# Gate columns moved into the first value products, and their chain into token columns during head 0

**Profile.** How to read it: one execution, slowest core, us unless ns; L and a number is a source line. 1 busy time by engine, 2 the same in 40 slices (tenths; PEclk the granted TensorE clock), 3 DMA queues, 4 the chain that set the end, 5 groups by cost and what they waited for, 6 DMA issues and landing times.

```text
span 806.1 us, 17200 instructions; the slowest of 8 cores (797.9 to 806.1 us)
## 1 busy us (share of the span) xinstructions
PE 744.1 (92%) x5500; PEld 704.7 (87%) x5500; DVE 540.6 (67%) x1027; ACT 430.5 (53%) x889; POOL 393.2 (49%) x376
## 2 busy tenths in 40 slices
PE   3788999778999999999999999999898978999995
PEld 3688989768999899999899889989898958999994
DVE  3477836896135567546854586457566788999996
ACT  4577745242437465645656365547444425666653
POOL 0025345868831343233350355034454557887873
PEclk9679999899999999999999999999999969999998
DMA  8996344325563943444473534342456444888850
GB/s 239 294 241 224 112 124 153 109 107 178 162 123 115 77 159 93 144 71 114 134 129 86 126 105 111 101 117 94 157 140 223 135 183 171 264 277 260 277 191 28
DMA packets 37848, 123.93 MB, mean 154 GB/s; under 512 B 4496, under 2 KB 8752, under 8 KB 37760
## 3 DMA queue, kind: packets, MB, share of 16 engines
q1 hardware_dynamic: 37168, 120.83, 51.9%
q0 software_dynamic: 528, 1.97, 1.0%
q10 hardware_dynamic: 64, 0.03, 0.0%
HBM read 122.25 MB, written 0.56 MB: 152 GB/s over the span
## 4 chain that ended last, share of the span: by engine, by line
PE 58%; DVE 17%; issue 12%; DMA 4%; POOL 4%; ACT 3%; DVEq 1%; SPq 0%; ACTq 0%; POOLq 0%
PE ps L517 16%; PE ps L519 15%; PE ps L518 15%; DMA w_raw<-in_wts 4%; PE ps L672 4%; POOL w_lo L1663 3%; DVE f_lo L1142 3%; DVE cv_a L1582 2%; ACT w_hi L837 1%; PE ps L683 1%; DVE cv_b L1582 1%; DVE w_lo L1142 1%; PE ps L587 1%; PE ps L656 1%; PE ps L684 1%
## 5 line engine op out<-in xcount | busy, mean ns | idle before, releaser
L1663 POOL TENSOR_TENSOR w_lo<-w_raw,w_hi 128x256 fp32r<-128x256 f32 x284 | 260.1, 948 | 264.3 <-ACT w_hi L837 264.0
L517 PE MATMUL ps<-h_hi,w_hi 128*128 128x256 f32 (+2 forms) x664 | 212.2, 320 | 11.3 <-POOL w_lo L1663 11.0
L518 PE MATMUL ps<-h_lo,w_hi 128*128 128x256 f32 (+2 forms) x664 | 207.2, 312 | 0.0
L519 PE MATMUL ps<-h_hi,w_lo 128*128 128x256 f32 (+2 forms) x664 | 207.1, 312 | 0.0
L517 PEld LDWEIGHTS ps<-h_hi,w_hi 128*128 128x128 f32 x664 | 129.6, 195 | 18.6 <-issue 12.1
L837 ACT CAST w_hi<-w_raw 128x1024 fp32r<-128x1024 f32 x113 | 117.5, 1046 | 41.0 <-DMA w_raw<-in_wts 28.3
L519 PEld LDWEIGHTS ps<-h_hi,w_lo 128*128 128x128 f32 x664 | 129.2, 195 | 6.3
L518 PEld LDWEIGHTS ps<-h_lo,w_hi 128*128 128x128 f32 x664 | 129.2, 195 | 6.2
L517 PE MATMUL ps<-w_hi,h_hi 128*128 128x256 f32 x320 | 90.4, 283 | 0.0
L1142 DVE TENSOR_TENSOR w_lo<-w_raw,w_hi 128x1024 fp32r<-128x1024 f32 x42 | 55.9, 1333 | 51.0 <-ACT w_hi L837 49.8
L519 PE MATMUL ps<-w_hi,h_lo 128*128 128x256 f32 x320 | 89.9, 281 | 0.0
(11 more groups left out here) (264 smaller groups left out, 1695.1 us busy)
## 6 DMA issues: line engine op xcount, KB each, us to landing
w_raw<-in_wts SPq DMA_DIRECT2D x179, 512.0 KB, 4.8
f_raw<-in_wts SPq DMA_DIRECT2D x32, 512.0 KB, 4.9
x_in<-in_x SPq DMA_DIRECT2D x4, 512.0 KB, 8.6
x_in<-in_x SPq DMA_DIRECT2D x1, 2048.0 KB, 13.8
m_bc<-m_rows SPq DMA_DIRECT2D x16, 128.0 KB, 10.3
a_bc<-a_rows SPq DMA_DIRECT2D x16, 128.0 KB, 13.6
x_in<-in_ctx SPq DMA_DIRECT2D x1, 1024.0 KB, 6.3
x_win<-in_x POOLq DMA_DIRECT2D x1, 1024.0 KB, 10.4
```

The lines of the kernel that those rows point to most:

```text
L517: mm(dst, s_hi, m_hi, start=first, stop=False)
L518: mm(dst, s_hi, m_lo, start=False, stop=False)
L519: return mm(dst, s_lo, m_hi, start=False, stop=last)
L1663: ins = gp.tensor_tensor(slots(n)[1][:, part], raw(n)[:, part], slots(n)[0][:, part].bitcast(F32), ALU.subtract)
```

**Starting point.**

| | us |
|---|---|
| median of 3 runs | 807.06 |
| the profiled execution, its own time | 807.65 |
| its span, slowest core | 806.1 (cores: 797.9 to 806.1) |
| TensorE busy | 744.1 (92%) |
| VectorE busy | 540.6 (67%) |
| ScalarE busy | 430.5 (53%) |
| GpSimd busy | 393.2 (49%) |

**Computes.**

```python
p = h @ w_in                                   # h: modulated RMSNorm of the tokens
q, k = silu(conv1d_w3(p[q and k columns]));  v = p[v columns]
g = p[..., OFF_G:OFF_O] + gate_b               # 32 gate columns: (i, f) x 2 directions x 8 heads
ig, lf = (g[0], g[2]), (log_sigmoid(g[1]), log_sigmoid(g[3]))
# per head and direction, b = running sum of lf in scan order:
dmat = b[:, None] - b[None, :] + ig[None, :]   # masked to the past
m_t = max(b + m, dmat.max(-1)); w = exp(dmat - m_t)
h = (a_inter * (C q) + (q k^T * w) v) / max(|den|, exp(-m_t))
```

**Change tried.** Order: the head list starts with the value products of heads 0 and 1. The gate tile stands behind their two weight tiles in the load order, and its 32 used columns are put beside the 256 value columns in own buffers (vg_hi, vg_lo), so that each of the ten value parts is 24 matmuls of 288 columns instead of 256. The gate projection ahead of channel step 4 is gone, and with it `gate_rows` and its advances.

Gate chain: the gates now stand in token columns ([128 tokens, 2 kinds x 2 directions x 8 heads x 10 chunks], 160 columns a kind). ScalarE copies them out with each value part. Prefix sums become two triangular matmuls, one matmul of ones with a scan of 159 over chunks; the peak is reduced on VectorE, turned, reduced and spread again by TensorE. Only the window's rows are still made as [64, 256] rows. The chain's pieces hang on parts of head 0: masks at the fifth value part, gate values and logs at the tenth, `gate_sums` and `gate_peak` at k's second part, `turn_peak` and `window_maxima` at its third, `spread_peak`, `window_rows`, `gate_arguments` at q, `turn_rows` (now four transposes), `gate_columns` and `weighted_values(0)` at o. "turn 0" stands behind the first k part of head 1, "outer 0" behind its third, the outputs behind q, "turn_h 0" behind the first k part of head 2. The row broadcast of head 0 moves behind the load of the third k tile.

`by_pool` keeps its rule of two in three from GATES_AT on; the tile numbers behind it are one lower, and the bounds name v instead of k.

```diff
@@ head_items
+        values = [("v", part) for part in range(PARTS["v"])]
...
-        if g % 2 == 0:
-            order += [("v", part) for part in range(PARTS["v"])]
+        if g == 0:
+            order = values + order
+        elif g % 2 == 0:
+            order += values
...
+STEPS = {0: {}, 1: {("k", 0): ("turn -1",), ("k", 2): ("outer -1",), ("q", 0): ("out0 -1", "out1 -1", "norm -1")},
+         2: {("k", 0): ("turn_h -2",), **EVEN}}
...
-        if j == GATES_AT:
-            add("gates", entries=3)
...
+            if (kind, g) == ("v", 0):
+                add("gates", entries=0)
...
+LOAD_SUMS.update({TILE["q", 1]: [], TILE["q", 2]: [], TILE["o", 0]: [0, 1], TILE["k", 1]: [2, 3, 4], TILE["o", 1]: [5]})
+WITH_GATES = (TILE["v", 0], TILE["v", 0] + 1, TILE["gates"])
+BROADCAST[TILE["k", 2]] = 0
...
@@ by_pool
-    if TILE["c", GATES_AT] <= n < TILE["k", 0]:
+    if TILE["c", GATES_AT] <= n < TILE["v", 0]:
         return n % 3 != 0
...
@@ TensorE
-                if j == GATES_AT:
-                    for part in range(3):
...
-                        project("gates", pair(h_hi, h_lo, sl), sl.stop - sl.start, part=part)
...
+            def gate_sums():
+                pe.wait_ge(logs_ready, 1)
+                for q in range(2):
+                    for b in range(NB):
+                        nc.tensor.transpose(ps[0:64, B_S, (NB * q + b) * P:(NB * q + b + 1) * P], pad[:, q, b, :], ident[:, :])
+                half = H * NCH
+                mm(ps[:, B_G, 0:2 * half], ones[:, :], g_sum, start=True, stop=False)
+                for d, tri in enumerate((behind, ahead)):
+                    ins = mm(ps[:, B_G, d * half:(d + 1) * half], tri, g_l[:, d * half:(d + 1) * half], start=False, stop=d == 1)
+                ins.then_inc(row_sums, 1)
...
             def turn_rows():
-                pe.wait_ge(row_fac, 3)
-                blocks = [g_e[:, c * P:(c + 1) * P] for c in range(NCH)]
-                blocks += [w[:, c * P:(c + 1) * P] for w in (w_i, w_em) for c in range(NB)]
+                pe.wait_ge(row_fac, 2)
+                blocks = [w[:, c * P:(c + 1) * P] for w in (w_i, w_em) for c in range(NB)]
...
                     weights(n)
                     weights(n + 1)
+                    if g == 0:
+                        weights(TILE["gates"])
...
+                        two = [w[:, n % WS:n % WS + 2, k, :] for w in (w_hi, w_lo)] if g else [vg_hi[:, k, :], vg_lo[:, k, :]]
+                        ins = products(bank(e, 2 * P if g else 2 * P + 32), ([h[:, k, c0:c0 + P] for h in (h_hi, h_lo)], two),
...
+                if (kind, g, part) == ("v", 0, 5):
+                    turn_masks()
+                if (kind, g) == ("k", 0) and part:
+                    {1: gate_sums, 2: turn_peak}[part]()
+                elif (kind, g) in (("q", 0), ("o", 0)):
+                    {"q": spread_peak, "o": turn_rows}[kind]()
...
@@ ScalarE
-                    if (j, c) == (GATES_AT + 1, "c"):
-                        act.wait_ge(row_abs, 1)
-                        fn(g_e[:, :], g_e[:, :], ACT.Exp).then_inc(row_exp, 1)
...
+            def gate_logs():
+                act.wait_ge(row_abs, 1)
+                fn(g_e, g_e, ACT.Exp).then_inc(row_exp, 1)
+                act.wait_ge(row_exp, 1)
+                fn(g_s, g_e, ACT.Ln, bias=1.0).then_inc(row_ln, 1)
+                fn(g_u, g_e, ACT.Identity, bias=1.0).then_inc(row_ln, 1)
+
+            def window_rows():
+                act.wait_ge(row_args, 1)
+                fn(w_a, w_m, ACT.Exp, scale=-1.0, bias=mb[:, 0:1]).then_inc(row_fac, 1)
+                fn(w_em, w_em, ACT.Exp, scale=-1.0).then_inc(row_fac, 1)
...
                 elif kind == "q":
+                    if g == 0:
+                        window_rows()
                     act.wait_ge(full, e + 1)
...
+                    if g == 0:
+                        act.wait_ge(row_args, 2)
+                        fn(g_e, g_e, ACT.Exp).then_inc(row_fac, 1)
...
+                        if g == 0:
+                            hi_split(TILE["gates"] + AHEAD)
+                            gate_logs()
...
@@ VectorE (gate_rows and its advances are removed)
-                advance(rows, 1)
...
-                advance(rows, 3)
-            advance(rows, 100)
...
+                    else:
+                        gate_values()
+                if (kind, g, part) == ("v", 0, 4):
+                    gate_masks()
+                if (kind, g, part) == ("k", 0, 1):
+                    gate_peak()
+                if (kind, g, part) == ("k", 0, 2):
+                    window_maxima()
+                if (kind, g) == ("q", 0):
+                    gate_arguments()
+                if (kind, g) == ("o", 0):
+                    gate_columns()
+                    weighted_values(0)
                 if kind == "k" and part == 2:
...
@@ GpSimd
-                    pool.wait_ge(full, ENTRY["gates"] + 3)
-                    gp.dma_start(g_keep[:, :], keep_d).then_inc(rows_in, 16)
-                    gp.dma_start(w_keep[:, :], kwin_d).then_inc(rows_in, 16)
-                    make(gp.memset(g_one[:, :], 1.0))
...
+            pool.wait_ge(full, ENTRY["wc", KT - 1] + 1)
+            make(gp.memset(keep_rows, 0.0))
+            for d in range(2):
+                gp.dma_start(keep_rows[32 * d:32 * d + NCH], keep_d[32 * d:32 * d + 1, :].rearrange(
+                    "o (c p) -> (o c) p", p=P)).then_inc(rows_in, 16)
+            gp.dma_start(gate_b, gb_d).then_inc(rows_in, 16)
+            gp.dma_start(w_keep, kwin_d).then_inc(rows_in, 16)
...
@@ SyncE
-                if n == TILE["q", 1]:
-                    broadcast_rows(0)
...
-                    sp.dma_start(gbias[:, :], gb_d).then_inc(par_in, 16)
```

More of the change, by code:

```diff
@@ L134, in steps_behind @@
 def steps_behind(kind, g, part):
-    names = [s.split() for s in (ODD if g % 2 else EVEN).get((kind, part), ())]
+    names = [s.split() for s in STEPS.get(g, ODD if g % 2 else EVEN).get((kind, part), ())]
     return [(name, g + int(back)) for name, back in names if g + int(back) >= 0]
@@ L435, in raw, with gates_raw @@
             return f_raw[:, b - RAW - 1] if b > RAW else w_raw[:, b]
+        def gates_raw(n):
+            return raw(n).rearrange("p k (q r) -> p k q r", r=32)[:, :, :, 0:H] if n == TILE["gates"] else raw(n)
         def loaded(n):
@@ L1031, in _ @@
                         need(act, vw_ready, 2 * g)
+                    if part == 0 and g == 0:
+                        act.wait_ge(*drained(ENTRY["wc", KT - 1]))
+                    if g == 0:
+                        src = ps[:, e % RING, 2 * P:2 * P + 32].rearrange("p (q d h) -> p q d h", d=2, h=H)
+                        for d in range(2):
+                            slot = (7 - part if part < NL else 17 - part, part if part >= NL else (part - 2) % NL)[d]
+                            nc.scalar.copy(gates[:, :, d, :, slot], src[:, :, d, :])
                     nc.scalar.copy(v_tok[:, part, :, 0:P],
@@ L1251, in advance @@
-            def advance(rows, n):
-                for _ in range(n):
-                    next(rows, None)
-            rows = iter(())
-            def start_rows():
-                for part in range(3):
-                    dve.wait_ge(*drained(ENTRY["gates"] + part))
-                dve.wait_ge(rows_in, 32)
-                chain.step(vec.tensor_scalar(g_f[:, :], g_f[:, :], gbias[:, 1:2], None, ALU.add))
-                vec.scalar_tensor_tensor(out=g_e[:, :], in0=g_f[:, :], scalar=-1.0, in1=g_f[:, :],
-                                         op0=ALU.mult, op1=ALU.min).then_inc(row_abs, 1)
-                yield
-                dve.wait_ge(row_exp, 1)
-                dve.wait_ge(consts, N_CONSTS)
-                yield from gate_rows()
+            by_slot = [a.rearrange("p (d h c) -> p d h c", d=2, h=H) for a in (g_e, g_s, g_keep)]
@@ new lines, in gate_masks @@
+            def gate_masks():
+                dve.wait_ge(rows_in, 64)
+                dve.wait_ge(consts, N_CONSTS)
+                for q in range(2):
+                    vec.tensor_scalar(gate_b_diag[:, 64 * q:64 * q + 64], ident[0:64, 0:64], gate_b[:, q:q + 1], None,
+                                      ALU.mult).then_inc(gate_b_ready, 1)
+                chain.step(vec.tensor_scalar(behind, late[:, :], 1.0, None, ALU.min))
+                chain.step(vec.tensor_scalar(ahead, early[:, :], 1.0, None, ALU.min))
+                dve.wait_ge(masks_turned, 1)
+                chain.step(vec.tensor_copy(keep_tok, ps[:, B_T, 0:64].rearrange("p (d r) -> p d r", r=32)[:, :, 0:NCH]))
+                chain.step(vec.tensor_copy(gate_b_bc, ps[:, B_T, 64:64 + P].rearrange("p (q d r) -> p q d r", q=2, r=32)[
+                    :, :, :, 0:H]))
+                for d, at, chunks in SEGMENTS:
+                    n = at.stop - at.start
+                    chain.step(vec.tensor_copy(by_slot[2][:, d, :, at],
+                                               keep_tok[:, d, chunks].unsqueeze(1).broadcast_to([P, H, n])))
```

(1 more changed line is left out.)

253 lines of the change are left out of this document (137 added, 116 removed).

**Outcome.** Change in run time: -1.5%.

| | before | after |
|---|---|---|
| time, median | 806.94 us (4 runs, 806.72 to 808.30) | **794.94 us** (4 runs, 794.12 to 796.18) |
| ratio, 95% interval | | 0.9849 [0.9832, 0.9866] |
| the profiled execution, its own time | 807.65 | 795.17 |
| span, slowest core (all eight) | 806.1 (797.9 to 806.1) | 793.6 (785.5 to 793.6) |

12.0 us were won; 14.4 were forecast (792.6, range 777 to 803).

The account below looks back on a forecast made before the run. TensorE was taken to bound the whole kernel, with VectorE's gate row work slower from convolution to merge. Removing 34.8 us and adding 20.4 nets 14.4 us won: 792.6 us, range 777 to 803 (own waits' bounds 783 to 802).

Parts of the forecast that it names:

- the stretch between: Fifth channel tile to merge end: 21.2 us lost to waits and half clock, all counted won less 1.5 us.
- VectorE's row work the cause: Convolution and merge: VectorE's gate chain in channel rows makes weight residuals late; TensorE stands still 14.0 us.
- wait for the gate logs: Behind two k parts in head 0: logs ready at V + 9.5, asked for at V + 11.2, so hidden.
- wait at the turn of k: Before head 0's first k transposes: TensorE waits 9.0 us for VectorE's k product, bounds 5 and 13.
- half clock behind the waits: After the waits at the first value product and first k turn: 3.0 us in all, bounds 0 and 5.
- A wait at the sums: Sign of a wrong forecast, at head 0's gate sums: ScalarE's table load or its order costed too low.
- V + 36.6: Time k is ready in head 0, 36.6 us after V, the end of the value products.
- the second cover: Head 0's row broadcasts: TensorE uses what VectorE makes of them only at V + 54, so lateness costs nothing.
- A: Rival: head 0's waits vanish as the chain hides; 29.2 us won, 777.9 us; chance 20%.
- B: Rival: GpSimd stays the bound in convolution and merge through VectorE's two-input operations; 807.6 us, no change; chance 7%.
- C: Rival: VectorE's head 0 chain slowed 1.9 times beside GpSimd; 814.6 us, slower, deciding from factor 1.6; chance 8%.
- D: Rival: the change does less than it says, for the residuals' share; held true of that half, no time given.

Follow-up runs that it names:

- all_by_pool: Changed kernel with GpSimd making all three of three weight residuals from the fifth channel tile to the merge stage's end; 799.67 us, a lower-clock execution included.
- half_share: Changed kernel with GpSimd making one of two weight residuals, not two of three, from the fifth channel tile to the merge stage's end; 794.21 us.
- late_exp: Changed kernel with ScalarE's Exp behind the tanhs, and VectorE's gate-column copies and weighted values behind the k and q products; 791.74 us.

**Why the prediction was right, and where it missed.**

**Removed, 34.8 forecast, 33.1 measured.** The gate projection's 14.1 and the transposes' 1.0 us are gone as worked out. Of the stretch between, 101.2 became 83.2: 18.0 us, and 19.7 were counted. This is the term that was sized too large. The 28 tiles took 3.2 us more than their pace alone, and 1.5 were allowed: three residuals are still late by 1.7 in all, the tiles run at 2.90 and 2.87 us where 2.885 and 2.835 were taken (some 0.7), and 0.8 stand in no row of the waits. The cause was told too simply. "VectorE's row work the cause" holds for 14.8 of the 18 us, and 3.0 came down ScalarE's queue; and "GpSimd slows with it" was one way of the two by which a late weight came about, the other being VectorE's queue. The sum did not suffer, as the change removes all of it.

**Added, 20.4 forecast, 20.8 measured:**

| term | forecast | measured |
|---|---|---|
| 32 columns more in ten parts | 3.5 | 3.55 (3.18 against 2.825 a part) |
| small products | 2.1 | 2.7 (between regular parts: 0.57, 1.23, 0.02, 0.44, 0.47) |
| wait at the gate tile | 2.4 | 1.95 |
| wait for the gate logs | 0 | 0.5 |
| wait for the window rows | 0.4 | 0 |
| wait at the turn of k | 9.0 | 8.3 |
| half clock behind the waits | 3.0 | 3.8 (first value part 1.6; turn, scores and next part 2.2) |

33.1 - 20.8 = 12.3 us; the two profiled executions differ by 12.5. A wait at the sums is what the forecast named as a sign that ScalarE's table load or its order was costed too low. The wait came, but from VectorE: its steps of 160 columns behind the logs took 0.59 to 0.68 us beside GpSimd's residuals, where 0.33 was taken, and 0.32 once GpSimd had paused (229.05 and 234.52 us above). It was not the table load: ScalarE's timeline, kernel after,

```profile
223.67 1.28 ACT L1040 ACT_TABLE_LOAD   x1
224.97 0.34 ACT L1040 ACTIVATE vw<-vw 128x160 f32<-128x160 f32 x1
```

shows 1.28 us and the function right behind, and the rounding ahead of it ends at 223.65. The Trainium skill (ScalarE: Activation LUTs, What ACT_TABLE_LOAD costs) has a drain of about as long on top; this trace does not agree with that.

That k was ready at V + 36.6 as forecast is luck in part, as errors cancel in it. VectorE began the peak at V + 13.4 where V + 12.2 was taken, and the weighted values took 4.00 us, and 0.45 ahead of them, where 3.46 were taken; against that, the peak and the window sums took 3.7 where 4.6 were taken, and the convolution and tanh products of k and q 10.0 where 10.8 were. The broadcasts, costed at nothing against 11 us of cover, took up to 15.6 and held VectorE up by 2.6; the second cover that the forecast named, TensorE's late use of them, is what kept that free in the kernel after.

**Rivals.** A (the chain hides) did not come: the wait and the clock are there, and closing head 0 up by hand moves waits into heads 1 and 2. B is out by all_by_pool: 3.0 us a tile beside the convolution without the rows, where it needs more than 4.29. The Trainium skill (GPSIMD Engine Reference, Key points) lets two-input operations of VectorE hold GpSimd up. The trace agrees as far as tiles between 97 and 185 us take 2.8 to 3.5 us in the kernel after, but it was with the rows that they took 4.3, and without them at most the 1.7 us of late residuals is left to it. C would have needed VectorE's whole chain at 1.6 times its length: single steps took twice theirs beside GpSimd, but the chain from the peak to k took 257.66 - 234.52 = 23.1 us where 24.4 were taken. D, that the share does little by itself, agrees with half_share.

**What to carry to other kernels.**

When work is moved from a stage bound by several in-order queues to a stage that was full, cost the first as what the matmul pace leaves and walk the second queue by queue: here both sums came out within 2 us, in part because errors cancelled. Look for the cause of a late tile on every engine that touches it, since one engine's long operations also sit ahead of another's roundings. A wait that is closed up is only won as far as the next steps have slack: here moving the operations that stood ahead of k won 2.6 us, and moving the turn itself won nothing that the runs show.

**What the hardware showed.**

The clock behind a short pause is not the same on all cores of one execution. Busy time by stretch, kernel after, 180 to 200 us, core 6 and then core 1:

```profile
180.00:200.00 20.00, 18.05 (x129) 17.88 (x128) 2.12 (x6) 6.92 (x25) 11.36 (x25) 0.91 0.53 167
```

```profile
180.00:200.00 20.00, 17.88 (x136) 17.71 (x135) 4.29 (x13) 8.83 (x34) 7.77 (x19) 1.00 0.63 198
```

Core 6 paused 1.95 us ahead of the first value product and core 1 2.12; the one then ran at half clock for a part, the other did not. Of the eight cores three took 3.3 us for that part (1, 3 and 4) and five 4.5 to 4.8, and the five did not pause longer: 1.9 to 2.4 us against 2.1 to 2.2. What decides it is not shown. Over the whole span core 1 was granted 0.970 and took 785.5 us, core 6 0.962 and 793.6. The time is the slowest core's, so a few microseconds saved on every core need not show in full: 3.8 on late_exp's median core were 2.6 in its time.
